# Order of the first loads, of x's high and low parts, and of the statistic of x in a two-layer decoder trunk

## The chip, the cores and the metric

The kernel runs on one core of one Trainium2 chip. The metric is the device time of one launch in microseconds (us), as the median of several runs.

## What is computed

Two layers of a decoder trunk on x of 512 tokens and 1024 features, in float32. Cut to what matters here:

```python
def rms_norm(x, gain):
    y = x * rsqrt(mean(x * x, axis=-1) + 1e-6)
    return y * gain

for l in range(2):
    h = rms_norm(x, attn_norm[l])
    x = x + token_mix(h, ...)        # proj = h @ w_in[l], then GLA, DSA and MLA heads, then @ w_out[l]
    h = rms_norm(x, mlp_norm[l])
    x = x + square(relu(h @ w_up[l])) @ w_down[l]
```

## The kernel before

x lies transposed in SBUF, eight blocks `x[:, k]` of 128 features by 512 tokens. Every large product is made of three float32r matmuls per block of 128: the stationary weights and the moving activations are each split into a high part (rounded to float32r) and a low part (the rest), and low x high, high x high and high x low are added in PSUM. For the weights, ScalarE writes the high part `wh` (line 870), VectorE or GpSimd the low part `wl` (line 1132 or 425). For x with its gain, ScalarE writes `xgh` (line 877) and VectorE `xgl` (line 1141).

The weights come as a stream of blocks, 128 x 1024 floats (512 KB), called units. Two buffers `raw`, `wh` and `wl` turn by turn hold them: SyncE loads the next raw block (line 388) when the low part of the block two before is written. Unit u+2 is split by ScalarE once TensorE has finished unit u. Units 0 and 1 are the indexer's queries (`iq0`, `iq1`), unit 2 is `small` (some latent, key and rotary columns), units 3 to 5 are `dv` (token-major values), then follow the other columns of w_in, 24 units in all, then w_out and the MLP.

The factor 1/rms of x is not multiplied into x. It is applied to the products instead: GpSimd adds the squares of the eight blocks into `lnb` (`sum_square`, lines 406 and 409; the squares are ScalarE's, line 880, in two buffers, so that square k waits for sum k-2). TensorE multiplies `lnb` by ones, which sums over the partitions (`total`, line 528, into bank name `xstat`), ScalarE makes `rb` = exp(-0.5 ln(.)) of it (lines 931 and 934), and VectorE multiplies the results of the units by `rb` (line 1168). Four transposes turn `rb` into one column per block of tokens (`rcol`, line 586), used as a scale for the token-major units.

The order on each engine is written out by hand. An engine waits on semaphores: `xh_ready` and `xl_ready` count the high and low parts of x, `hi_ready` and `lo_ready` those of the weights, `sq_ready` and `sq_summed` the squares and sums, `rb_ready` the factor. The table `USES` fixes which of the eight PSUM banks each result takes, and in which order the results follow one another in a bank.

Ahead of the loop over layers, ScalarE issues the loads of the gains and of the eight blocks of x, GpSimd those of the constants `con` (1200.5 KB) and the other parameters `par` (768 KB). ScalarE then splits units 0 and 1, and for each block of x writes the high part and the square. VectorE writes the low parts of units 0 and 1 and then those of x; ahead of the loop it also waits for constants and parameters. In the loop, VectorE begins with a wait for `rb_ready` and only then writes the low part of unit 2, evacuates unit 0, and so on:

```python
                vec.wait_ge(*rb_ready.at(l, 0))
...
                for u in range(N_IN):
                    if u not in POOL_LOW:
                        low_part(u % 2, hi_ready.at(l, u + AHEAD))
                    tasks(u)
```

For layer 1 the high parts, low parts, squares and sums of x are made at the end of layer 0, block by block, as the last MLP products are added; only the loop's body, from unit 0 on, is common to both layers.

Of the kernel before, what the change touches and what calls it, by code (L numbers as in the profile page):

```python
# [23 lines left out]
KB = D // P  # L24
# [35 lines left out]
G_ATTN, G_MLP, G_BIAS, G_GLA, G_DQ, G_DK, G_DSA, G_QLAT, G_KVLAT, G_MQ, G_MK, G_MLA = (  # L60
    0, 8, 16, 18, 22, 23, 24, 26, 28, 29, 30, 31)
# [60 lines left out]
def part_of(j):  # L122
# [4 lines left out]


USES = (
    [("iq0", 0), ("xstat", 6), ("iq1", 1), ("rcol", 7), ("small", 0),  # L130
     ("dv0", 4), ("dv1", 5), ("dv2", 6), ("dv3", 7), ("cq", 1), ("glr", 6)]
    + [(f"rel{i}", 2 + i % 2) for i in range(3 * IDX_H)]
# [70 lines left out]
def build_trunk(nc, x_in, stream, params, consts, out):  # L203
    with ExitStack() as ctx:
# [6 lines left out]
        def place(name, shape, dt=F32, at=None):  # L211
            words = int(np.prod(shape[1:]))
            off = cursor[0] if at is None else at
            if at is None:
                cursor[0] += (4 * words + 31) // 32 * 32
                assert cursor[0] <= base + 207 * 1024, (name, cursor[0] - base)
            t = nc.alloc_sbuf_tensor_at(name, list(shape), dt, offset=off)
            return t, off

        x, _ = place("x", [P, KB, T])  # L220
        xgh, xh0 = place("xgh", [P, KB, T], F32R)
# [47 lines left out]
        rcol, _ = place("rcol", [P, TB])  # L269
# [24 lines left out]
        def gain(c, lo=0, hi=P):  # L294
            return par[lo:hi, c:c + 1]
# [3 lines left out]
        def S(name, per=1, start=0):  # L299
            return Sem(ctx, nc, name, per, start)  # L300

        x_loaded = [ctx.enter_context(nc.semaphore(f"x_loaded{d}")) for d in range(KB)]
# [5 lines left out]
        hi_ready = S("hi_ready", N_UNIT)  # L308
# [57 lines left out]
        def alone(eng):  # L366


            eng.sem_inc(passed, 1)
# [12 lines left out]
        @block.sync  # L382
        def _(sp):
            with sp.Fori(0, (DEPTH * N_UNIT + AHEAD) // 2) as i:
                for s in range(2):

                    sp.wait_ge(lo_ready.sem, 2 * i + (s + 1))
                    sp.dma_start(raw[:, s], stream[2 * i + s]).then_inc(raw_loaded[s], 16)
            for d in range(KB):

                sp.wait_ge(*x_ready.at(DEPTH, d - KB))
                sp.dma_start(out[:, d], x[:, d]).then_inc(out_stored, 16)
            sp.wait_ge(out_stored, 16 * KB)


        @block.gpsimd
        def _(pool):
            pool.memset(ones[:], 1.0).then_inc(ones_ready.sem, 1)

            def sum_square(l, half, k):  # L400

                e = half * KB + k
                pool.wait_ge(*sq_ready.at(l, e))
                if k == 0:
                    alone(pool)
                    op = pool.tensor_copy(lnb[:], sqb[:, k % 2])
                else:
                    pool.wait_ge(*sq_summed.at(l, e - 1))
                    op = pool.tensor_tensor(lnb[:], lnb[:], sqb[:, k % 2], ALU.add)
                op.then_inc(sq_summed.sem, 1)  # L410

            pool.dma_start(con[:], consts).then_inc(const_loaded, 16)
            pool.dma_start(par[:, W_GATE:N_PAR], params[0][:, W_GATE:N_PAR]).then_inc(par_loaded, 16)
            for k in range(KB):
                sum_square(0, 0, k)
            with pool.Fori(0, DEPTH) as l:

                pool.wait_ge(*x_ready.at(l, -1))
                alone(pool)
                pool.memset(ikp[:], 0.0).then_inc(zeroed.sem, 1)  # L420
                pool.memset(gqp[:], 0.0).then_inc(zeroed.sem, 1)
                pool.wait_ge(*lo_ready.at(l, POOL_LOW[0] + AHEAD - 1))
                for u in POOL_LOW:
                    pool.wait_ge(*hi_ready.at(l, u + AHEAD))
                    pool.tensor_tensor(wl[:, u % 2], raw[:, u % 2], wh[:, u % 2], ALU.subtract)\  # L425
                        .then_inc(lo_ready.sem, 1)
                    if u == 7:
                        pool.wait_ge(*B.filled(l, "rel23"))
                        alone(pool)
                        pool.memset(sct[:], 0.0).then_inc(zeroed.sem, 1)  # L430
                    if u == 19:
                        pool.wait_ge(*B.filled(l, "mv1"))
                        alone(pool)
                    if u in (19, 21):
                        pool.memset(ke[:, (u - 19) // 2], 0.0).then_inc(zeroed.sem, 1)
                for k in range(KB):
                    sum_square(l, 1, k)

                pool.wait_ge(*xl_ready.at(l, 2 * KB - 1))
                pool.dma_start(par[:], params[l + 1]).then_inc(par_loaded, 16)  # L440

                def add_share(g, d):

                    pool.wait_ge(dn_freed[d % 2].sem, l * 16 + g * 4 + (d // 2 + 2))
                    pool.tensor_tensor(x[:, d], x[:, d], rsb[:, d % 2], ALU.add).then_inc(x_ready.sem, 1)  # L445

                with pool.Fori(0, GROUPS - 1) as g:
                    for d in range(KB):
                        add_share(g, d)
                for d in range(KB):  # L450
                    add_share(GROUPS - 1, d)
                    if d >= 1:
                        sum_square(l + 1, 0, d - 1)
                sum_square(l + 1, 0, KB - 1)
# [3 lines left out]
        def _(pe):  # L458
# [58 lines left out]
            with pe.Fori(0, DEPTH) as l:  # L517
# [4 lines left out]
                def unit(u, before=None):  # L522
                    feature_unit(l, u, UNITS[u], xgh, xgl, before=before)

                def total(name, half):
                    pe.wait_ge(*sq_summed.at(l, half * KB + KB - 1))
                    pe.wait_ge(*B.vacant(l, name))
                    pe.matmul(B[name][:], ones[:], lnb[:], start=True, stop=True).then_inc(*B.on_fill(name))
# [47 lines left out]
                pe.wait_ge(*dn_freed[0].at(l, -1))  # L576
                alone(pe)
                unit(0, before=x_part)
                total("xstat", 0)
                pe.wait_ge(*dn_freed[1].at(l, -1))  # L580
                alone(pe)
                unit(1)
                pe.wait_ge(*rb_ready.at(l, 0))
                pe.wait_ge(*B.vacant(l, "rcol"))
                for tb in range(TB):
                    m = pe.transpose(B["rcol"][:, tb * P:(tb + 1) * P], rb[:, tb * P:(tb + 1) * P], ident)
                m.then_inc(*B.on_fill("rcol"))
                unit(2)
                token_units(l, 3, DV_BLOCKS, DVW, "dv")
                unit(6)  # L590
                pe.wait_ge(*B.freed(l, "dv1"))
# [268 lines left out]
        @block.scalar  # L860
        def _(act):
            act.dma_start(par[:, 0:W_GATE], params[0][:, 0:W_GATE]).then_inc(gains_loaded, 16)
            for d in range(KB):
                act.dma_start(x[:, d], x_in[:, d]).then_inc(x_loaded[d], 16)
            act.wait_ge(*ones_ready.at(0, 0))

            def split(s, loads):

                act.wait_ge(raw_loaded[s], 16 * loads)
                act.activation(wh[:, s], raw[:, s], ACT.Copy).then_inc(hi_ready.sem, 1)  # L870
# [1 line left out]

            act.preload_act_table_set("natural_log_exp_and_others")

            def gained(l, half, k, dst, g):

                act.activation(dst[:, k], x[:, k], ACT.Copy, scale=gain(g + k)).then_inc(xh_ready.sem, 1)
                if k >= 2:
                    act.wait_ge(*sq_summed.at(l, half * KB + k - 2))
                act.activation(sqb[:, k % 2], x[:, k], ACT.Square).then_inc(sq_ready.sem, 1)  # L880

            split(0, 1)
            split(1, 1)
            act.wait_ge(gains_loaded, 16)
            for k in range(KB):
                act.wait_ge(x_loaded[k], 16)
                gained(0, 0, k, xgh, G_ATTN)
            act.wait_ge(const_loaded, 16)
            with act.Fori(0, DEPTH) as l:
                links = [0]  # L890
# [232 lines left out]
        def _(vec):  # L1123
# [5 lines left out]
            def low_part(s, hi_wait):  # L1129

                vec.wait_ge(*hi_wait)
                vec.tensor_tensor(wl[:, s], raw[:, s], wh[:, s], ALU.subtract).then_inc(lo_ready.sem, 1)  # L1132

            low_part(0, hi_ready.at(0, 0))
            low_part(1, hi_ready.at(0, 1))
            vec.sem_inc(x_ready.sem, x_ready.start)

            def gained_low(l, half, k, dst_h, dst_l, g):

                vec.wait_ge(*xh_ready.at(l, half * KB + k))  # L1140
                vec.scalar_tensor_tensor(dst_l[:, k], x[:, k], gain(g + k), dst_h[:, k],  # L1141
                                         ALU.mult, ALU.subtract).then_inc(xl_ready.sem, 1)

            vec.wait_ge(gains_loaded, 16)
            for k in range(KB):
                vec.wait_ge(x_loaded[k], 16)
                gained_low(0, 0, k, xgh, xgl, G_ATTN)
            vec.wait_ge(const_loaded, 16)
            vec.wait_ge(par_loaded, 16)
            with vec.Fori(0, DEPTH) as l:  # L1150
# [486 lines left out]
```

## Time and profile before

| | |
|---|---|
| median of 3 runs | 1358.93 us (1358.61 to 1363.98) |
| the profiled execution's own time | 1362.79 us |
| its span | 1361.1 us |
| TensorE matmul (PE) busy | 1305.0 us, 96% |
| VectorE (DVE) busy | 812.4 us, 60% |
| ScalarE (ACT) busy | 548.3 us, 40% |
| GpSimd (POOL) busy | 252.3 us, 19% |
| HBM read | 107.46 MB |

All times in the rows are microseconds from the span's start, and those of a single instruction, where so marked, nanoseconds. PE is TensorE's matmul, DVE VectorE, ACT ScalarE, POOL GpSimd, SP SyncE. Matmuls overlap in the pipeline, so a row's duration is longer than the step to the next one; the step from start to start tells the rate. In the chain of waits each piece ends where the next begins.

### The profile page before, as it was taken

Reading aid. Unit: us, or ns where it says so; the run is one execution under the profiler, and the core shown is the slowest. Engines: PE = TensorE matmul, PEld = TensorE weight load, DVE = VectorE, ACT = ScalarE, POOL = GpSimd, SP = SyncE. Lnnn points to the kernel's source line nnn. Section 1 sums busy time; section 2 is a strip of 40 time slices with the busy share of each in tenths; the row PEclk is TensorE's granted clock in tenths of the full one; section 3 lists DMA queues with packets and bytes.
Section 4 is the critical chain, followed back from the end, with each engine's and each line's share of the span. In section 5 each row is a group of like instructions: output and inputs, shape, how many; then the busy total and the mean of one; then the engine's idle time right before and its main releaser. Section 6 shows DMA issues by size and latency. Waiting matters only on the chain.

```text
span 1361.1 us, 19335 instructions
## 1 busy us (share of the span) xinstructions
PE 1305.0 (96%) x5952; PEld 997.3 (73%) x5952; DVE 812.4 (60%) x1252; ACT 548.3 (40%) x875; POOL 252.3 (19%) x159
## 2 busy tenths in 40 slices
PE   4999999889999999999999999998999999999997
PEld 3755577568888888888885656874788888888886
DVE  4568887744454454544755888967345544445448
ACT  4465344744322313323434644357343232242334
POOL 5022231002011020110530322400020201102016
PEclk9999999989999999999999999999999999999999
DMA  5211121002332222322321111200132322232233
GB/s 199 94 32 63 47 78 47 1 16 95 114 104 97 93 92 95 105 92 92 107 81 62 63 47 62 94 1 1 47 117 98 102 92 93 92 103 97 92 102 129
DMA packets 31025, 110.35 MB, mean 81 GB/s; under 512 B 3568, under 2 KB 3568, under 8 KB 30832
## 3 DMA queue, kind: packets, MB, share of 16 engines
q1 hardware_dynamic: 29088, 103.82, 22.9%
q0 software_dynamic: 576, 3.63, 0.7%
q10 hardware_dynamic: 1296, 2.12, 0.5%
q8 instruction: 30, 0.49, 0.1%
q14 instruction: 35, 0.29, 0.1%
HBM read 107.46 MB, written 2.10 MB: 80 GB/s over the span
## 4 chain that ended last, share of the span: by engine, by line
PE 91%; DVE 3%; issue 2%; ACT 2%; POOL 1%; DMA 1%; DVEq 0%; ACTq 0%; SPq 0%; POOLq 0%
PE bank L816 17%; PE bank L815 17%; PE bank L817 17%; PE bank L477 6%; PE bank L479 6%; PE bank L478 6%; PE bank L511 2%; PE bank L603 2%; PE bank L499 2%; PE bank L500 2%; PE bank L498 2%; PE bank L704 1%; PE bank L731 1%; PE bank L716 1%; PE bank L688 1%
## 5 line engine op out<-in xcount | busy, mean ns | idle before, releaser
L870 ACT ACTIVATE wh<-raw 128x1024 fp32r<-128x1024 f32 x194 | 204.8, 1056 | 396.4 <-PE bank L817 239.0
L1132 DVE TENSOR_TENSOR wl<-raw,wh 128x1024 fp32r<-128x1024 f32 x158 | 247.0, 1563 | 96.1 <-ACT wh L870 88.5
L815 PE MATMUL bank<-hh,wl 128*128 128x512 f32 x512 | 200.0, 391 | 0.0
L815 PE MATMUL bank<-xmh,wl 128*128 128x512 f32 x512 | 199.3, 389 | 0.0
L817 PE MATMUL bank<-xml,wh 128*128 128x512 f32 x512 | 199.2, 389 | 0.0
L817 PE MATMUL bank<-hl,wh 128*128 128x512 f32 x512 | 199.2, 389 | 0.0
L816 PE MATMUL bank<-xmh,wh 128*128 128x512 f32 x512 | 199.2, 389 | 0.0
L816 PE MATMUL bank<-hh,wh 128*128 128x512 f32 x512 | 199.2, 389 | 0.0
L445 POOL TENSOR_TENSOR x<-x,rsb 128x512 f32<-128x512 f32 x64 | 86.7, 1355 | 578.2 <-DVE rsb L1496 578.2
L477 PE MATMUL bank<-xgh,wl 128*128 128x512 f32 x368 | 151.1, 411 | 24.0 <-DVE xgl L1141 18.4
L1485 DVE TENSOR_TENSOR sqb<-tf 128x512 f32<-128x512 f32 x64 | 44.3, 692 | 181.4 <-ACT hh L1103 181.4
L479 PE MATMUL bank<-xgl,wh 128*128 128x512 f32 x368 | 144.7, 393 | 0.0
L478 PE MATMUL bank<-xgh,wh 128*128 128x512 f32 x368 | 144.5, 393 | 0.0
L425 POOL TENSOR_TENSOR wl<-raw,wh 128x1024 fp32r<-128x1024 f32 x36 | 85.8, 2382 | 280.9 <-ACT wh L870 280.9
L1101 ACT ACTIVATE tf<-bank 128x512 f32<-128x512 f32 x64 | 38.4, 600 | 204.4 <-PE bank L817 204.4
L1496 DVE TENSOR_TENSOR rsb<-bank,rb 128x512 f32<-128x512 f32 x64 | 44.3, 691 | 119.1 <-PE bank L817 115.4
L477 PEld LDWEIGHTS bank<-xgh,wl 128*128 128x128 f32 x368 | 69.8, 190 | 57.1 <-DVE xgl L1141 21.9
L815 PEld LDWEIGHTS bank<-hh,wl 128*128 128x128 f32 x512 | 96.1, 188 | 20.5 <-issue 0.5
L815 PEld LDWEIGHTS bank<-xmh,wl 128*128 128x128 f32 x512 | 96.1, 188 | 20.5 <-DVE xml L1141 0.4
L816 PEld LDWEIGHTS bank<-hh,wh 128*128 128x128 f32 x512 | 96.1, 188 | 20.3 <-issue 0.5
L817 PEld LDWEIGHTS bank<-hl,wh 128*128 128x128 f32 x512 | 96.1, 188 | 19.9
L817 PEld LDWEIGHTS bank<-xml,wh 128*128 128x128 f32 x512 | 96.1, 188 | 19.9
(186 smaller groups left out, 1862.6 us busy)
## 6 DMA issues: line engine op xcount, KB each, us to landing
raw<-in_stream SPq DMA_DIRECT2D x194, 512.0 KB, 3.3
x<-in_x ACTq DMA_DIRECT2D x8, 256.0 KB, 12.8
out_y<-x SPq DMA_DIRECT2D x8, 256.0 KB, 4.1
par<-in_params POOLq DMA_DIRECT2D x2, 788.0 KB, 4.7
con<-in_consts POOLq DMA_DIRECT2D x1, 1200.5 KB, 9.7
par<-in_params POOLq DMA_DIRECT2D x1, 768.0 KB, 11.6
par<-in_params ACTq DMA_DIRECT2D x1, 20.0 KB, 2.5
```

The source lines that it names most:

```text
L425: pool.tensor_tensor(wl[:, u % 2], raw[:, u % 2], wh[:, u % 2], ALU.subtract)\
L445: pool.tensor_tensor(x[:, d], x[:, d], rsb[:, d % 2], ALU.add).then_inc(x_ready.sem, 1)
L477: pe.matmul(bank[:], wk_l, act_h[:, k], start=(n == 0), stop=False)
L478: pe.matmul(bank[:], wk_h, act_h[:, k], start=False, stop=False)
L479: m = pe.matmul(bank[:], wk_h, act_l[:, k], start=False, stop=last)
L815: pe.matmul(B.t[s][:], wl[:, s, n_block(k)], src_h[:, k], start=(k == 0), stop=False)
L816: pe.matmul(B.t[s][:], wh[:, s, n_block(k)], src_h[:, k], start=False, stop=False)
L817: m = pe.matmul(B.t[s][:], wh[:, s, n_block(k)], src_l[:, k], start=False, stop=(k == KB - 1))
L870: act.activation(wh[:, s], raw[:, s], ACT.Copy).then_inc(hi_ready.sem, 1)
L1132: vec.tensor_tensor(wl[:, s], raw[:, s], wh[:, s], ALU.subtract).then_inc(lo_ready.sem, 1)
L1485: vec.tensor_tensor(sqb[:, s], tf[:, s], tf[:, s], ALU.mult).then_inc(hid_ready.sem, 1)
L1496: vec.tensor_tensor(rsb[:, s], B.t[s][:], rb[:], ALU.mult).then_inc(dn_freed[s].sem, 1)
```

## The change

Loads of x: ScalarE issues blocks 0, 2, 4, 6; GpSimd issues blocks 1, 3, 5, 7, waits until blocks 6 and 7 have landed, and then issues constants and parameters. ScalarE splits unit 0, writes all eight high parts of x, splits unit 1, and then makes the eight squares. VectorE writes the low part of unit 0, the eight low parts of x, and then the low part of unit 1. In the loop, TensorE's `total("xstat", 0)` goes from behind unit 0 to behind unit 1, the transposes of `rb` from ahead of unit 2 to behind it, and `small` (unit 2) takes bank 2 instead of bank 0.

```diff
 USES = (
-    [("iq0", 0), ("xstat", 6), ("iq1", 1), ("rcol", 7), ("small", 0),
+    [("iq0", 0), ("iq1", 1), ("xstat", 6), ("small", 2), ("rcol", 7),
...
+            for d in range(1, KB, 2):
+                pool.dma_start(x[:, d], x_in[:, d]).then_inc(x_loaded[d], 16)
+            for d in (KB - 2, KB - 1):
+                pool.wait_ge(x_loaded[d], 16)
             pool.dma_start(con[:], consts).then_inc(const_loaded, 16)
...
                 unit(0, before=x_part)
-                total("xstat", 0)
                 pe.wait_ge(*dn_freed[1].at(l, -1))
                 alone(pe)
                 unit(1)
+                total("xstat", 0)
+                unit(2)
                 pe.wait_ge(*rb_ready.at(l, 0))
                 pe.wait_ge(*B.vacant(l, "rcol"))
                 for tb in range(TB):
                     m = pe.transpose(B["rcol"][:, tb * P:(tb + 1) * P], rb[:, tb * P:(tb + 1) * P], ident)
                 m.then_inc(*B.on_fill("rcol"))
-                unit(2)
...
-            for d in range(KB):
+            for d in range(0, KB, 2):
                 act.dma_start(x[:, d], x_in[:, d]).then_inc(x_loaded[d], 16)
...
             split(0, 1)
-            split(1, 1)
             act.wait_ge(gains_loaded, 16)
             for k in range(KB):
                 act.wait_ge(x_loaded[k], 16)
-                gained(0, 0, k, xgh, G_ATTN)
+                gained_high(k, xgh, G_ATTN)
+            split(1, 1)
+            for k in range(KB):
+                squared(0, 0, k)
...
             low_part(0, hi_ready.at(0, 0))
-            low_part(1, hi_ready.at(0, 1))
...
             for k in range(KB):
                 vec.wait_ge(x_loaded[k], 16)
                 gained_low(0, 0, k, xgh, xgl, G_ATTN)
+            low_part(1, hi_ready.at(0, 1))
```

`gained_high` is the high part's line of `gained`, `squared` its wait and square; elsewhere `gained` calls both in the old order.

TensorE at the end of unit 0 and the start of unit 1, before (`xgh` and `xgl` are x's parts, `wh` and `wl` the weights', `lnb` the sum of squares):

```order
L479 MATMUL bank<-xgl,wh 128x512
L527 ISA [waits sq_summed]
L528 MATMUL bank<-lnb,ones 128x512 [waits bank6_freed]
L461 REGISTER_ALU [waits down_freed1]
L469 ISA [waits lo_ready]
L477 MATMUL bank<-xgh,wl 128x512 [waits bank1_freed]
L478 MATMUL bank<-xgh,wh 128x512
```

TensorE at the end of unit 1 and the start of unit 2, now:

```order
L483 MATMUL bank<-xgl,wh 128x512
L531 ISA [waits sq_summed]
L532 MATMUL bank<-lnb,ones 128x512 [waits bank6_freed]
L465 REGISTER_ALU
L473 ISA [waits lo_ready]
L481 MATMUL bank<-xgh,wl 128x512 [waits bank2_freed]
L482 MATMUL bank<-xgh,wh 128x512
```

The wait for the sum and the statistic's matmul moved from between units 0 and 1 to between units 1 and 2.

ScalarE ahead of the loop, before:

```order
L870 ACTIVATE wh<-raw 128x1024 [waits raw_loaded0]
L870 ACTIVATE wh<-raw 128x1024 [waits raw_loaded1]
L877 ACTIVATE xgh<-x,par 128x512 [waits x_loaded0,gains_loaded]
L880 ACTIVATE sqb<-x 128x512
L877 ACTIVATE xgh<-x,par 128x512 [waits x_loaded1]
L880 ACTIVATE sqb<-x 128x512
L877 ACTIVATE xgh<-x,par 128x512 [waits x_loaded2]
L880 ACTIVATE sqb<-x 128x512 [waits sq_summed]
```

ScalarE at the last high parts of x, now:

```order
L881 ACTIVATE xgh<-x,par 128x512 [waits x_loaded5]
L881 ACTIVATE xgh<-x,par 128x512 [waits x_loaded6]
L881 ACTIVATE xgh<-x,par 128x512 [waits x_loaded7]
L874 ACTIVATE wh<-raw 128x1024 [waits raw_loaded1]
L887 ACTIVATE sqb<-x 128x512 x2
L887 ACTIVATE sqb<-x 128x512 [waits sq_summed] x6
```

The first square stood behind the first high part; it now stands behind all eight and behind the split of unit 1.

## Rows read from the trace of the kernel before

**Rows 1.** The page: busy time, share of the span, instructions of each engine.
```profile
PE 1305.0 (96%) x5952; PEld 997.3 (73%) x5952; DVE 812.4 (60%) x1252; ACT 548.3 (40%) x875; POOL 252.3 (19%) x159
```

**Rows 2.** Chain of waits, layer 0's start: start us, us, what.
```profile
13.86 1.09 POOL lnb L406
...
25.24 1.55 POOL lnb L409
26.91 1.12 PE bank L528 x2
...
33.94 0.23 PE bank L477
```

**Rows 3.** Timeline of ScalarE, layer 0's start: start us, us, engine, line, operation.
```profile
1.30 4.64 ACTq L864 DMA_DIRECT2D x<-in_x  x8
...
11.49 1.06 ACT L870 ACTIVATE wh<-raw 128x1024 fp32r<-128x1024 f32 x1 [3.17 <-DMA raw<-in_stream]
...
13.07 0.61 ACT L880 ACTIVATE sqb<-x 128x512 f32<-128x512 f32 x1
...
28.07 0.69 ACT L931 ACTIVATE rb<-bank,con 128x512 f32<-128x512 f32 x1 [0.22 <-PE bank L528]
```

**Rows 4.** VectorE: low parts of x, ns min/median/max; one low part of weights.
```profile
L1141 DVE SCALAR_TENSOR_TENSOR xgl<-x,par,xgh x8: 747/1766/1775, 13.7 to 23.9; 128x512 fp32r<-128x512 f32 x8
...
29.56 1.23 DVE L1132 TENSOR_TENSOR wl<-raw,wh 128x1024 fp32r<-128x1024 f32 x1 [3.92 <-ACT rb L934]
```

**Rows 5.** Timeline of GpSimd, layer 0's start.
```profile
15.10 11.69 POOL L409 TENSOR_TENSOR lnb<-lnb,sqb 128x512 f32<-128x512 f32 x7 [0.16 <-POOL lnb L406]
```

**Rows 6.** Timeline of TensorE, layer 0's start.
```profile
14.53 0.80 PE L477 MATMUL bank<-xgh,wl 128*128 128x512 f32 x1 [14.53 <-DVE xgl L1141]
...
15.97 0.63 PE L477 MATMUL bank<-xgh,wl 128*128 128x512 f32 x1
```

**Rows 7.** DMA: queues to 10 us; landing: parameters, first raw, x; windows, last column GB/s.
```profile
q0 software_dynamic: 126, 1.21, 29.5%
q1 hardware_dynamic: 257, 0.99, 29.1%
q10 hardware_dynamic: 395, 0.50, 19.3%
...
par<-in_params POOLq DMA_DIRECT2D x1, 768.0 KB, 11.6
...
DMA to landing us min/median/max: 3.9/3.9/3.9
...
DMA to landing us min/median/max: 5.0/12.8/13.4
...
0.00:11.10 11.10, 0.00 (x0) 0.00 (x0) 1.22 (x1) 2.34 (x2) 1.63 (x7) 1.00 0.80 284
0.00:12.50 12.50, 0.00 (x0) 0.00 (x0) 1.22 (x1) 3.35 (x4) 1.63 (x7) 1.00 0.83 300
```

**Rows 8.** Chain of waits, layer 1's start: start us, us, what.
```profile
692.18 0.50 PE bank L477
...
693.14 0.86 PE bank L528 x2
...
699.49 0.44 PE bank L586 x4
```

**Rows 9.** Timeline of TensorE behind two gaps of 2.41 us (end of attention, both layers).
```profile
302.01 0.80 PE L477 MATMUL bank<-xgh,wl 128*128 128x512 f32 x1 [2.41 <-DVE x L1478]
...
304.73 0.52 PE L477 MATMUL bank<-xgh,wl 128*128 128x512 f32 x1
...
972.16 0.50 PE L477 MATMUL bank<-xgh,wl 128*128 128x512 f32 x1 [2.41 <-DVE x L1478]
```

**Rows 10.** Timeline of GpSimd and VectorE where neither works beside the other.
```profile
307.39 1.34 POOL L409 TENSOR_TENSOR lnb<-lnb,sqb 128x512 f32<-128x512 f32 x1 [3.39 <-ACT sqb L880]
...
302.74 0.75 DVE L1141 SCALAR_TENSOR_TENSOR xml<-x,par,xmh 128x512 fp32r<-128x512 f32 x1 [0.79 <-ACT xmh L877]
```

More of the change, by code:

```diff
@@ L873, in _, with gained_high, squared @@
             act.preload_act_table_set("natural_log_exp_and_others")
-            def gained(l, half, k, dst, g):
+            def gained_high(k, dst, g):
                 act.activation(dst[:, k], x[:, k], ACT.Copy, scale=gain(g + k)).then_inc(xh_ready.sem, 1)
+            def squared(l, half, k):
                 if k >= 2:
@@ L880, in gained @@
                 act.activation(sqb[:, k % 2], x[:, k], ACT.Square).then_inc(sq_ready.sem, 1)
+            def gained(l, half, k, dst, g):
+                gained_high(k, dst, g)
+                squared(l, half, k)
             split(0, 1)
-            split(1, 1)
             act.wait_ge(gains_loaded, 16)
```

## The prediction

> **What bounds the kernel now.** I read the page first: TensorE is busy for 1305.0 of 1361.1 us [rows 1], so a change counts only by what it adds to or takes from TensorE's 56 us of gaps, and it touches two places: the start of layer 0, and the start of layer 1, where the same loop body runs again. The rest of the order is as before.
>
> In the chain of waits of layer 0's start [rows 2], the chain leaves the DMAs at 12.5 us and then runs through GpSimd's sum of squares: a copy at 13.86, seven additions from 15.10 [rows 5], the last from 25.24 to 26.8, and from there over the statistic (matmul of line 528) into unit 1 and unit 2. So the eight squares' sum, one link each 1.69 us ((25.24 - 15.10) / 6), is the limit, and not the loads. ScalarE's timeline [rows 3] says why the sum begins at 13.86: the split of unit 1's weights waits for its DMA until 11.49, then come the first high part and, at 13.07, the first square. VectorE's low parts of x [rows 4] take from 13.7 to 25.6, since they follow the squares' rhythm; the matmuls of unit 0 wait for them and start at 14.53 [rows 6].
>
> In layer 1 [rows 8] the sum is ready when unit 0 ends: the statistic follows unit 0 at once (693.14), unit 1 follows it (694.00), the transposes (699.49) and unit 2 (699.93) follow without a gap. Square root, its use on VectorE and unit 2's low part all lie under unit 1.
>
> **The change, term by term.** (1) The statistic behind unit 1 takes that cover away, in both layers. VectorE waits for the statistic's result (rb) before it makes unit 2's low part, and now unit 1 is over by then. The price, from layer 0's rows: the statistic's matmuls end at 26.91 + 1.12 = 28.03 [rows 2], Ln starts at 28.07 [rows 3], the low part, behind Ln and Exp, starts at 29.56 and takes 1.23 [rows 4], so it is ready 2.76 us after the matmuls' end. TensorE follows 0.06 later, and its first matmul after a wait takes 0.50 and not 0.23 [rows 8]. The four transposes (0.44), which wait for the same result, come behind unit 2 at their old price. In layer 1 unit 0 ends at 693.14, unit 1 takes 5.49 and the statistic 0.86, as now in the other order: 699.49. Unit 2's first matmul ends at 699.49 + 2.76 + 0.06 + 0.50 = 702.81 instead of 700.16, and with the transposes behind it the value units start **3.1 us later** (2.65 + 0.44). Nothing ahead of unit 1 gives this back, as the sum was ready there. The raw weights of units 4 and 5 are asked for later by as much; the first raw block took 3.9 us to land, beside the other loads [rows 7]; from about 702.3 that is 706.2, and their split comes after unit 2 at 708.1, so they stay hidden.
>
> (2) The clock behind that wait. TensorE's first matmuls, nine of them, start 0.43 us apart, which is the 1.2 GHz level (from 14.53 to 15.97 are the fill of 0.59 and two such steps [rows 6]); later ones 0.23, the 2.4 GHz level [rows 2]. After a gap of 2.41 us six matmuls, from 302.01 to 304.73, were at 0.43; after an equal gap the one at 972.16 already took 0.50 and not 0.80, and none was at 0.43 [rows 9]. The new gap is 2.8 us. Ends: nothing, and nine steps of 0.20, 1.8 us. The nearest rows say 6 x 0.20 = 1.2 once in two; I take 0.6.
>
> (3) Layer 0, when x is there. ScalarE issues four blocks instead of eight, 0.58 us each, and is through at 3.6 instead of 5.9 [rows 3]. The first weights land at 1.20 + 3.9 = 5.1 [rows 7], the split ends at 6.2, and eight high parts of 0.61 would be done at 11.1. But x must have landed. In the first 10 us GpSimd's queue (constants, parameters) moved 1.21 MB, SP's 0.99 and ScalarE's (x) only 0.50 [rows 7]; the last x, issued at 5.3 (5.94 less 0.6), took 13.4 and landed at 18.7. Now x has two queues and no constants against it. x and two weight blocks are 3.15 MB, with the third weight block, asked for at about 7.5, it is 3.67 MB. The DMAs had moved 11.1 x 284 = 3.15 MB by 11.1 us and 12.5 x 300 = 3.75 MB by 12.5 [rows 7]. So the last block of x lands between 11.1 and 12.5; I take 12.5, as the queues share. The highs end at 13.2, the second split at 14.2, the first square at 14.8: **0.9 us later than now** for GpSimd.
>
> (4) The sum itself. Beside the low parts an addition takes 1.56 and VectorE's low part 1.77; apart they take 1.34 and 0.75 [rows 2, 4, 10]. Now the low parts of x follow the highs and end at about 14.0, before the sum, and only the low part of unit 1's weights (14.35 to 15.6) meets the copy. The Trainium skill, "SBUF — State Buffer", Who interferes with whom, says that a VectorE instruction with two SBUF inputs and a GpSimd one that reads SBUF exclude one another wholly; by that rule the copy starts at 15.6, is shorter as it then runs alone, and the sum ends a few tenths later than below. I go by the row of the copy beside a low part, 1.09 [rows 2]: 14.85 to 15.94. Seven additions at 1.34 + 0.14 between them (1.69 less 1.55, rows 2) make 10.3: **the sum ends at 26.2, against 26.8**. Squares (0.61 each) keep ahead of it.
>
> (5) TensorE in layer 0. Unit 0 starts near 8.3 and ends by 14.8; unit 1 waits for its low part (15.6) and ends at 21.1, 12.4 us earlier than now. This is the change's visible effect, but TensorE then idles 5 us for the sum. After that I take 1.2 GHz: statistic from 26.27, 1.12 + 2 x 0.43 = 1.98, to 28.25. Unit 2 from 31.07: 0.80 for the first as at 14.53, eight steps of 0.43, fifteen of 0.229: 38.7, and 39.2 with the transposes. Now the value units start at 39.43 (33.94 + 5.49) [rows 2]. Gain **0.3 us**.
>
> (6) Costs taken at nothing: constants and parameters, issued at about 12.5 and done near 20, are wanted by ScalarE after its squares (about 24) and by VectorE before unit 2 (29); if the sum were three times shorter this cover would be gone. GpSimd's issues of x and its two waits end before its first square. Bank 2 instead of 0 for unit 2 is free long before. High parts ahead of squares: inside (3).
>
> Sum: + 3.1 + 0.6 - 0.3 = **+3.4 us**. The profiled execution took 1362.79 us, so it would be 1366.2; its own runs' median is 1358.93, 3.9 lower, and I give 1358.93 + 3.4 = **1362.3**. A measurement of this kernel can tell about 0.5%, 6.8 us, from no change; the three runs themselves lie 5.4 apart. So I forecast no difference that can be told, with a lean to slower.
>
> **Rivals.** *The early start pays.* x lands at 11.1, the sum ends 1.4 earlier, and TensorE stays at 2.4 GHz (statistic 0.86 less, unit 2 less by 0.30 + 8 x 0.20 = 1.9), no slow matmul in layer 1. Layer 0 gains 0.3 + 1.4 + 0.9 + 1.9 = 4.5, layer 1 loses 3.1: -1.4, 1357.5. For it: the equal gap of 2.41 us that cost no clock. Against: idle of 5 us, and no row in which the clock held over it. Chance 0.2, of which half for the whole of it and half for a part (near 1360).
>
> *GpSimd's queue is late (slower).* Half of x goes through the queue that took 11.6 us for the parameters [rows 7]. Its fourth block is issued at about 3.3; if it takes 11.6 it lands at 14.9, 2.4 later than in (3), and sum, statistic and unit 2 follow one for one: +5.8, 1364.7; if it takes the 13.4 of x today, 16.7, +7.6, 1366.5. It decides from a landing at 15.9 on, where the loss passes 6.8 us. Against: those transfers shared with 6 MB, and these go ahead of 2 MB of them. Chance 0.15.
>
> *The clock falls at both gaps.* Nine matmuls at 0.43 behind layer 1's gap are 1.8 instead of 0.6: +4.6, 1363.5. The Trainium skill, "TensorE: Matmul & The Clock Gate", What's actually happening, has the array throttled by default and released by activity, so that an idle stretch brings half rate back; the row at 302.01 agrees and the one at 972.16 [rows 9] does not. Chance 0.15.
>
> *The start was not the limit it seems:* another part of the program moves by more than the start, such as the clock in the attention part. Nothing in the order points there; 0.05.
>
> **How the numbers follow.** Forecast 0.45 (1361 to 1364, by the 0.6 and by x's landing at 11.1 to 12.5), early start 0.2, late queue 0.15, clock 0.15, other 0.05. Range 1358.0 to 1366.5: below it half of the full early start, above it what is beyond the worst queue. Slower by over 0.5% (above 1365.7): half of the late queue, 0.07, and 0.01 of other. Faster by over 0.5%: 0.02. Same: 0.90.
>
> **What would show it.** In layer 1 of the new profile the statistic at about 698.6 plus any offset, a gap of about 2.8 us in TensorE before unit 2, ended by VectorE's low part, transposes behind unit 2. In layer 0: first matmul near 8.3, unit 1 over near 21, additions 1.34 long, the last ending near 26.2, value units starting near 39.2. I am wrong if the last addition ends before 24 or after 28, if layer 1's gap is under 2 us, or if units 4 and 5 wait for raw weights.

## The result, and the profile after

The changed kernel took 1367.59 us (median of 5, 1365.0 to 1370.23) against 1359.22 us for the kernel before in the same comparison: ratio 1.0045, 95% interval 1.0026 to 1.0065. In a second comparison, with twelve runs of the changed kernel, it took 1366.51 against 1360.89: ratio 1.0038, interval 1.0025 to 1.0052. So it is slower, by 5 to 6 us as the ratios have it, just inside half a per cent, and both intervals exclude no change. (The medians alone stand 8.4 and 5.6 us apart.) The profiled execution took 1370.23 us, with a span of 1368.5, 7.4 us above the profiled execution of before.

TensorE in layer 0 of the changed kernel, from the last matmul of unit 1 on: start us, us, and in brackets idle time before it and what ended it. Line 532 is the statistic (line 528 of before), lines 481 to 483 are 477 to 479.

```profile
22.86 0.39 PE L483 MATMUL bank<-xgl,wh 128*128 128x512 f32 x1
27.96 2.07 PE L532 MATMUL bank<-lnb,ones 128*128 128x512 f32 x2 [4.71 <-POOL lnb L409]
32.91 0.79 PE L481 MATMUL bank<-xgh,wl 128*128 128x512 f32 x1 [2.88 <-DVE wl L1146]
33.49 0.63 PE L482 MATMUL bank<-xgh,wh 128*128 128x512 f32 x1
...
39.04 0.40 PE L483 MATMUL bank<-xgl,wh 128*128 128x512 f32 x1
...
41.36 0.60 PE L591 MATMUL bank<-con,rb 128*128 128x128 f32 x4
41.72 0.37 PE L502 MATMUL bank<-wh,xgl 128*128 128x280 f32 x1
```

The reader sees both gaps that the prediction named: 4.71 us for the sum, then 2.88 for VectorE's low part of unit 2. From 33.49 to 39.04 lie thirteen steps of 0.43 us, the 1.2 GHz level. Unit 1 is over at about 23.1; before, unit 1 and the transposes behind it were over by 33.94, where unit 2 is already under way [rows 2]. Yet the value units begin at 41.72, where before they did at 39.27.

The engines on which the sum hangs. First the timeline of ScalarE in the changed kernel (881 is the high part, 874 the split, 887 the square):

```profile
13.85 1.34 ACT L881 ACTIVATE xgh<-x,par 128x512 fp32r<-128x512 f32 x2 [0.46 <-DMA x<-in_x]
15.09 1.05 ACT L874 ACTIVATE wh<-raw 128x1024 fp32r<-128x1024 f32 x1
16.04 1.14 ACT L887 ACTIVATE sqb<-x 128x512 f32<-128x512 f32 x2
```

And the timeline of its GpSimd (416 is the load of the constants, 406 and 409 are the sum):

```profile
14.11 0.53 POOL L416 DMA_DIRECT2D con<-in_consts  x1 [10.38 <-DMA x<-in_x]
...
16.83 1.03 POOL L406 COPY lnb<-sqb 128x512 f32<-128x512 f32 x1 [1.66 <-ACT sqb L887]
18.02 9.81 POOL L409 TENSOR_TENSOR lnb<-lnb,sqb 128x512 f32<-128x512 f32 x7 [0.15 <-POOL lnb L406]
```

The sum starts 3.0 us later than before (16.83 against 13.86, [rows 2]) and takes 11.0 us instead of 12.9 (the seven additions 9.81 instead of 11.69, [rows 5]), because VectorE's low parts no longer run beside it. It ends 1.0 us later: 27.8.

The chain of waits at layer 1's start, which answers to [rows 8]:

```profile
694.60 0.50 PE bank L481
...
701.02 0.87 PE bank L532 x2
701.92 0.70 ACT rb L945
702.64 0.64 ACT rb L948
703.40 1.24 DVE wl L1146
704.75 0.79 PE bank L481
705.54 0.43 PE bank L482
```

What was under unit 1 is now the chain itself: Ln, Exp, low part, then unit 2.

The difference of the two profiled executions can be put together from four stretches of TensorE's timeline (here for all kernels of this study; "half" counts the matmuls 0.43 us apart, so at 1.2 GHz, in layer 1's stretch behind its gap; "rest" is what is left of the span):

```
kernel                    value units  from there to   last wait of unit 0  half  rest   span
                          in layer 0   that last wait  to value units, l. 1
before                    39.27        652.91          13.08                0     655.84 1361.1
changed                   41.72        652.88          17.63                6     656.27 1368.5
changed, second profile   40.80        652.94          16.06                0     653.30 1363.1
a statistic only          41.68        651.97          18.98                13    654.37 1367.0
b start only              42.08        653.21          13.07                0     656.34 1364.7
c low part ahead          36.12        655.02          12.96                0     653.40 1357.5
d x on one queue          39.59        653.64          16.07                0     653.10 1362.4
f filled gap              38.82        652.92          16.06                0     654.50 1362.3
g = c and d               33.52        658.31          12.97                0     652.00 1356.8
h = a and c               38.46        651.80          12.95                0     652.59 1355.8
i raw block behind x      43.30        655.84          16.09                0     653.37 1368.6
j squares between         36.74        657.26          13.08                0     652.92 1360.0
k = j on one queue        37.19        653.35          13.07                0     655.59 1359.2
```

Changed less before: 2.45 in layer 0's start, 4.55 in layer 1's, 0.4 in the two long stretches together: 7.4 us. The long stretches hold work that the change does not touch. From one profiled execution to the next the first of them, from 651.80 to 658.31, varies by 6.5 us, and it goes with the granted clock from 215 to 230 us, in the attention part: 0.66 in g and j (658.31 and 657.26), 0.89 in c and i (655.02 and 655.84), 1.00 in the nine others (651.80 to 653.64). Executions of one kernel with a lower mean granted clock take longer (the changed kernel: 1365.0 us at 0.991, 1370.23 at 0.986).

### The profile page after: what moved, and what is told of

Read it like the earlier page. It is cut to its first block, busy times and chain, and to the rows that moved or that the text cites. A ratio compares the mean times of both kernels' runs of the same rounds, so it can differ in the third digit from the quotient of the medians.

```text
span 1368.5 us, 19196 instructions
## 1 busy us (share of the span) xinstructions
PE 1311.7 (96%) x5952; PEld 1000.8 (73%) x5952; DVE 807.0 (59%) x1252; ACT 549.2 (40%) x875; POOL 250.4 (18%) x163
## 4 chain that ended last, share of the span: by engine, by line
PE 90%; DVE 3%; ACT 2%; issue 2%; DMA 1%; POOL 1%; DVEq 0%; ACTq 0%; POOLq 0%
PE bank L820 17%; PE bank L819 17%; PE bank L821 17%; PE bank L481 6%; PE bank L483 6%; PE bank L482 6%; PE bank L515 3%; PE bank L607 2%; PE bank L503 2%; PE bank L504 2%; PE bank L502 2%; PE bank L708 1%; PE bank L735 1%; PE bank L720 1%; PE bank L692 1%
## 5 line engine op out<-in xcount | busy, mean ns | idle before, releaser
L481 PEld LDWEIGHTS bank<-xgh,wl 128*128 128x128 f32 x368 | 70.7, 192 | 55.2 <-issue 23.1
```

Source lines behind the costliest of these rows:

```text
L481: pe.matmul(bank[:], wk_l, act_h[:, k], start=(n == 0), stop=False)
```

## Experiments

All ratios are to the kernel before on the same chip. Its median was 1361.45 for a to d, 1360.89 for the changed kernel's second comparison and f to h, and 1360.77 for i to k. Runs of different groups are best set against each other by their ratios.

### a: the statistic's place alone

The kernel before, with only TensorE's sequence and the table of banks of the change.

```diff
                 unit(0, before=x_part)
-                total("xstat", 0)
...
                 unit(1)
+                total("xstat", 0)
+                unit(2)
...
-                unit(2)
```

> The kernel before with one part of the change: the statistic behind unit 1, the transposes behind unit 2, unit 2 in bank 2. Loads and the order of high parts and squares as before. Theory (the statistic's new place makes unit 2 wait for its own low part, in both layers): a gap of about 2.8 us in TensorE before unit 2 in each layer, + 2.6 us in layer 0 and + 3.1 in layer 1, and up to 1.8 us more behind each gap if the clock is at 1.2 GHz there: 1364.9 to 1368.5, likely 1366. Rival (the start-up loads are what costs): within 1 us of the kernel before, 1359.

1369.98 us, ratio 1.0054, interval 1.0035 to 1.0074. The time lies above the expected 1364.9 to 1368.5, but so did the kernel before above the 1359 that it was added to; by the ratio the loss is 7.4 us, where 7 was the likely value. The gap is there in both layers, here layer 0:

```profile
31.86 1.02 PE L528 MATMUL bank<-lnb,ones 128*128 128x512 f32 x2
35.76 0.49 PE L477 MATMUL bank<-xgh,wl 128*128 128x512 f32 x1 [2.88 <-DVE wl L1132]
```

Layer 0 loses 2.4 us, with no half-rate matmul behind the gap. In layer 1 the stretch takes 18.98 instead of 13.08 us: 3.0 as in every run with this gap, and 2.9 for matmuls at half rate:

```profile
703.82 0.79 PE L477 MATMUL bank<-xgh,wl 128*128 128x512 f32 x1 [2.87 <-DVE wl L1132]
704.40 0.63 PE L478 MATMUL bank<-xgh,wh 128*128 128x512 f32 x1
704.83 0.63 PE L479 MATMUL bank<-xgl,wh 128*128 128x512 f32 x1
```

The rival, the loads, falls for this part: none of them was changed here.

### b: the start-up alone

```diff
                 unit(0, before=x_part)
+                total("xstat", 0)
...
                 unit(1)
-                total("xstat", 0)
-                unit(2)
...
+                unit(2)
```

> The changed kernel with the statistic back behind unit 0 and the transposes ahead of unit 2: only loads and the order of split, high parts and squares are changed. Layer 1 should be as in the kernel before. In layer 0 the sum ends at 27.8 as in the changed kernel (26.8 before) and TensorE idles from 17.6 to 28. Theory: + 1.0 us for the sum, + 0.9 for the statistic at half rate and + 2 to 2.8 for unit 1 at half rate: 1363. If the clock did not matter: 1360. Rival (start-up loads cost all): 1367.

1364.02 us, ratio 1.0013, interval 0.9997 to 1.003. The time is near the expected 1363, but that is luck: a loss of about 4 us had been expected, and it is 1.8 by the ratio, not clear of no change, and 2.8 in the profile. Layer 1's stretch is 13.07, as before. In layer 0:

```profile
27.84 2.07 PE L532 MATMUL bank<-lnb,ones 128*128 128x512 f32 x2 [10.72 <-POOL lnb L409]
28.92 1.42 PE L481 MATMUL bank<-xgh,wl 128*128 128x512 f32 x1
30.13 0.63 PE L482 MATMUL bank<-xgh,wh 128*128 128x512 f32 x1
```

Early loads and high parts ahead of squares bring unit 0 forward, and TensorE idles 10.72 us, since the sum ends no earlier. The statistic then takes 2.07 us instead of 1.12, unit 1's first matmul is slow and four steps behind it are at half rate (not the ten to fourteen of the expected 2 to 2.8 us), and the value units start 2.8 us later than before. So neither half of the change pays by itself in layer 0.

### c: unit 2's low part ahead of the wait for rb

```diff
+                low_part(0, hi_ready.at(l, AHEAD))
                 vec.wait_ge(*rb_ready.at(l, 0))
...
-                    if u not in POOL_LOW:
+                    if u not in POOL_LOW and u > 0:
```

> The changed kernel, but VectorE writes the low part of unit 2 ahead of its wait for rb. Theory (the gap before unit 2 is this dependency): no gap before unit 2 in either layer; value units start 3 to 3.5 us earlier in layer 0 (the clock is low there anyway) and 3.1 + 1.2 = 4.3 earlier in layer 1, - 7.5 us: about 1360. Rival (unit 2 would wait for something else, its bank or raw weights): less than 2 us gained.

1358.83 us, ratio 0.9984, interval 0.9968 to 1.0001: 7.7 us below the changed kernel's 1366.51 (7.3 by the ratios), as the theory said (7.5). The 2.88 us are gone in both layers; the value units start at 36.12 in layer 0, 5.6 us earlier than in the changed kernel's first profile and 4.7 than in its second, and layer 1's stretch is 12.96. In layer 0 this is more than the 3 to 3.5 expected, as four half-rate steps are left of the thirteen and eight of those two profiles. The gap was this one dependency, and no other wait took its place.

### d: all of x on ScalarE's queue

```diff
-            for d in range(1, KB, 2):
-                pool.dma_start(x[:, d], x_in[:, d]).then_inc(x_loaded[d], 16)
...
-            for d in range(0, KB, 2):
+            for d in range(KB):
                 act.dma_start(x[:, d], x_in[:, d]).then_inc(x_loaded[d], 16)
```

> The changed kernel with all eight blocks of x issued by ScalarE as before; GpSimd still waits for blocks 6 and 7 before constants and parameters. Theory (bytes ahead of x decide, not the queue): last block lands within 1 us of the changed kernel's 14.2 and the time within 1 us of 1367.6. Rival (GpSimd's queue is late): last block lands at 12.5 or before, time 1.5 to 2.5 us lower. Third: one queue gets a smaller share beside the raw blocks, x lands 1 to 3 us later, 1368.5 to 1370.5.

1363.13 us, ratio 1.0009, interval 0.9996 to 1.0023: 3.4 us below the changed kernel's 1366.51 (3.9 by the ratios). x landed earlier on one queue, at 12.3, as the rival had it, so the theory's "within 1 us" is wrong:

```profile
12.97 0.69 POOL L414 DMA_DIRECT2D con<-in_consts  x1 [11.89 <-DMA x<-in_x]
```

But it was not GpSimd's queue that was late in the changed kernel. There its last two blocks, issued at 2.7 and 3.2, took 8.2 and 9.0 us, to 10.9 and 12.2. ScalarE's last, issued at 2.7, took 11.1, to 13.8. In the first 10 us x had moved 0.70 + 0.79 MB on two queues and 1.54 on one, the same. What differs is the third raw block: with four issues less in its queue, ScalarE splits unit 0 at 4.85 instead of 6.99, VectorE writes its low part, and SyncE asks for the next raw block at 7.3 instead of 9.5, ahead of the last of x. Run i tests this.

### The changed kernel again, and f: the gap filled

The first is the changed kernel, unedited. The second adds eight matmuls behind the statistic, of x's high part by itself, whose result nothing uses:

```diff
                 total("xstat", 0)
+                pe.wait_ge(*B.vacant(l, "rel1"))
+                for i in range(8):
+                    pe.matmul(B["rel1"][:], xgh[:, 0, 0:P], xgh[:, 0], start=True, stop=True)
```

> The changed kernel itself, beside the next three. Theory: 6 to 8 us slower than the kernel before of the same call; layer 0's value units 2.4 us later than there, layer 1's start 3.0 us longer plus 0 to 2.8 by the clock.

> The changed kernel with eight more matmuls of 512 columns (x's high part by itself, into bank 3, their result used by nothing) behind the statistic, in the gap before unit 2. They take 1.8 us at 2.4 GHz and 3.4 at 1.2 GHz, so in layer 0 they may hold unit 2 back by 0.6. Theory (half of the cost behind the gap is the clock): no matmul of unit 2 at 0.43 steps in layer 1, and fewer than the 14 of now in layer 0; 1 to 3 us faster than the changed kernel. Rival (the clock falls by itself, whatever the gap): slow matmuls in layer 1 still in about half of the executions, time equal within 1 us.

The changed kernel: 1366.51 us, ratio 1.0038, so 5.2 us slower and not the 6 to 8 expected. Its profile has no half-rate matmul behind layer 1's gap, where the first had six:

```profile
703.89 0.49 PE L481 MATMUL bank<-xgh,wl 128*128 128x512 f32 x1 [2.87 <-DVE wl L1146]
704.22 0.40 PE L482 MATMUL bank<-xgh,wh 128*128 128x512 f32 x1
```

With the gap filled: 1363.93 us, ratio 1.0015, interval 0.9999 to 1.0032, 2.6 us less than the changed kernel beside it. The two intervals overlap by 0.0007 (about 1 us), so the sum of the effect is less sure than its place, which the profile shows. TensorE in layer 0:

```profile
27.96 2.07 PE L532 MATMUL bank<-lnb,ones 128*128 128x512 f32 x2 [4.54 <-POOL lnb L409]
29.04 4.14 PE L589 MATMUL bank<-xgh 128*128 128x512 f32 x8
33.02 0.39 PE L481 MATMUL bank<-xgh,wl 128*128 128x512 f32 x1
33.25 0.39 PE L482 MATMUL bank<-xgh,wh 128*128 128x512 f32 x1
```

In layer 0 unit 2 starts 0.1 us later and runs at 0.23 from its first matmul on; the value units start at 38.82 instead of 41.72 or 40.80. Against these two profiles that puts a price on the clock behind the two gaps of layer 0: 2.0 to 2.9 us. For layer 1 this profile decides nothing, since one of two profiles without the filling also had none at half rate.

### g: both repairs

c and d together.

> The changed kernel with both repairs: unit 2's low part ahead of the wait for rb, and all of x on ScalarE's queue. Theory (the two costs add): layer 0's value units at 36.12 - 1.6 = 34.5 and layer 1 as before: 1.6 us below the run with the low part ahead, and 4 to 5 below the kernel before. Rival (TensorE's idle, now shorter, is refilled by another wait): value units not before 36.

1356.67 us, ratio 0.9968, interval 0.9946 to 0.9989: the fastest of the study, and clear of the kernel before, by about 4 us. The value units start at 33.52, 5.75 us ahead of before and 1.0 earlier than the theory's 34.5; the statistic took 1.12 us here, behind a gap of 3.10, and not 1.75 as in c. The profiled execution does not show all of this in its span: the stretch behind is 658.31 us instead of 652.91, most of it in the attention part, where the granted clock from 215 to 230 us was 0.66 here and 1.00 in the kernel before. The windows view of TensorE in g; columns: stretch us, its length, busy us (instructions), granted clock, DMA share, GB/s:

```profile
215.00:230.00 15.00, 14.31 (x74) 0.66 0.00 1
```

The same window of the kernel before:

```profile
215.00:230.00 15.00, 12.87 (x124) 1.00 0.11 37
```

### h: statistic and low part moved, start-up as before

The edits of a and c on the kernel before.

> The kernel before with the statistic behind unit 1 and unit 2's low part ahead of the wait for rb; loads and start order as before. Theory (the place of the statistic costs nothing once that part does not wait for it): within 1.5 us of the kernel before, value units near 39.0 in layer 0, layer 1's start as long as before (13.1 from the last wait of unit 0). Rival (the statistic's place costs by itself): 2 us or more slower.

1360.03 us, ratio 0.999, interval 0.9973 to 1.0007. The place behind unit 1 costs nothing that can be told once unit 2's low part does not wait for rb. In layer 0 it even starts the value units 0.8 us earlier than before, since the statistic stands behind unit 1, at 31.76, and no longer behind unit 0.

### i: the third raw block behind x

```diff
+            for d in (KB - 2, KB - 1):
+                vec.wait_ge(x_loaded[d], 16)
             low_part(0, hi_ready.at(0, 0))
```

> The changed kernel, but VectorE waits for blocks 6 and 7 of x before it writes the low part of unit 0, so that the third raw block is asked for behind x and not at 7.3; x stays on two queues. Theory (x lands at 13.8 on two queues and at 12.3 on one because the third raw block goes ahead of its last part, not because of the queue): last block by 12.4, GpSimd's issue of the constants at 12.6 instead of 14.1, value units of layer 0 1.5 us earlier than in the changed kernel, near 1365. Rival (two queues share worse): landing stays at 13.5 or later, time as the changed kernel's, 1366.5.

The landing is as expected: ScalarE's last block, issued at 2.7, took 9.9 us, to 12.6, on two queues, and GpSimd issued the constants at 12.91 instead of 14.11. So the third raw block's place explains 1.2 us of the landing. It does not explain all of d's gain: the sum starts at 16.22 here, at 16.83 in the changed kernel and at 14.71 in d. On two queues the blocks between land later, the third at 10.3 and the fifth at 12.0 us (10.1 and 12.0 in the changed kernel) against 9.0 and 10.3 on one, so that ScalarE has four high parts left at 12.0. Its timeline in i:

```profile
10.35 1.33 ACT L881 ACTIVATE xgh<-x,par 128x512 fp32r<-128x512 f32 x2 [1.54 <-DMA x<-in_x]
12.02 2.56 ACT L881 ACTIVATE xgh<-x,par 128x512 fp32r<-128x512 f32 x4 [0.34 <-DMA x<-in_x]
```

And in d, where it waits for no block:

```profile
7.96 5.11 ACT L879 ACTIVATE xgh<-x,par 128x512 fp32r<-128x512 f32 x8
```

That is 1.5 us at the end of the high parts (14.6 against 13.1). Whether any second queue would do this or GpSimd's alone, no run tells.

The time of i is not as expected: 1370.14 us, ratio 1.0053, interval 1.0031 to 1.0076. The edit did more than was meant. VectorE's low parts of x now start at 13.80 and run beside the sum:

```profile
12.91 0.53 POOL L416 DMA_DIRECT2D con<-in_consts  x1 [9.19 <-DMA x<-in_x]
13.44 0.54 POOL L417 DMA_DIRECT2D par<-in_params  x1
16.22 0.78 POOL L406 COPY lnb<-sqb 128x512 f32<-128x512 f32 x1 [2.24 <-ACT sqb L887]
17.16 11.66 POOL L409 TENSOR_TENSOR lnb<-lnb,sqb 128x512 f32<-128x512 f32 x7 [0.15 <-POOL lnb L406]
```

The additions take 11.66 us again, as before [rows 5], and units 0 and 1 end late, so that the statistic stands at 32.13. Its gain was a transfer's, its loss a contention that I had left out of the expectation.

### j and k: squares between the high parts

Early loads, statistic behind unit 0 as before, each square again behind its high part, unit 1's split and low part behind block 3; GpSimd adds four squares before it issues constants and parameters. k has all of x on ScalarE's queue.

```diff
+            for k in range(4):
+                sum_square(0, 0, k)
             for d in (KB - 2, KB - 1):
                 pool.wait_ge(x_loaded[d], 16)
...
-                gained_high(k, xgh, G_ATTN)
-            split(1, 1)
-            for k in range(KB):
-                squared(0, 0, k)
+                gained(0, 0, k, xgh, G_ATTN)
+                if k == 3:
+                    split(1, 1)
```

> The changed kernel's loads with the statistic back behind unit 0 and each square behind its high part, as before; unit 1's weights are split after block 3, and GpSimd adds four squares before it issues constants and parameters. Theory (the sum of squares is the limit of layer 0's start, and the high parts ahead of the squares gave away what the early loads bring): the first addition near 9, eight links of 1.7 us, the sum ends near 21 instead of 27.8, value units near 33.3 against 39.3 in the kernel before: 5 to 6 us faster than it. Rival (x arrives too slowly to be used): the sum ends at 25 or later, less than 2 us gained.

> The same with all of x on ScalarE's queue. Its issues hold ScalarE until 5.7 and the first split ends at 8.0, so the sum starts 1.5 us later than with two queues and ends near 22.5: 4 to 4.5 us faster than the kernel before. Rival (one queue is better here too, as without the split): faster than with two queues.

j: 1361.58 us, ratio 0.9995, interval 0.9977 to 1.0013. k: 1360.18 us, ratio 0.9989, interval 0.9972 to 1.0006. Both miss: no gain that can be told. The first half of the theory holds. The sum ended at 22.1 in j, 5.7 us earlier than in the changed kernel and 4.7 earlier than before, and at 23.1 in k. GpSimd's timeline in j:

```profile
7.95 0.67 POOL L406 COPY lnb<-sqb 128x512 f32<-128x512 f32 x1 [4.25 <-ACT sqb L889]
...
15.75 6.34 POOL L409 TENSOR_TENSOR lnb<-lnb,sqb 128x512 f32<-128x512 f32 x4
22.03 1.80 POOL L426 MEMSET ikp<- 128x2048 f32 x1
```

TensorE's timeline in j, statistic and transposes:

```profile
24.13 1.34 PE L534 MATMUL bank<-lnb,ones 128*128 128x512 f32 x2
...
30.81 0.60 PE L592 MATMUL bank<-con,rb 128*128 128x128 f32 x4
```

But now the sum is no longer the limit. Four low parts of x take 6.94 us beside it, the low part of unit 1 takes 2.13 instead of 1.23, unit 0 ends late, and the statistic starts at 24.13 without waiting for the sum. The value units start at 36.74, 2.5 us ahead of before instead of the 6 expected, and in j's profile the stretch behind is 4.4 us longer, again with a granted clock of 0.66 from 215 to 230 us. Why the clock is low there in the profiles of g and j was not found. An earlier start alone does not bring it: k starts its value units at 37.19 and h at 38.46, both ahead of before, with 1.00 in that window, and i, the latest of all, has 0.89. Whether j or k is the faster can't be told from their intervals.

## Why the prediction was right in kind and short in size

No difference of over half a per cent, with a lean to slower, was forecast, and the kernel is 0.4 to 0.5% slower. That this could not be told from no change was wrong: both intervals exclude it. By size, +3.4 us was forecast, and the comparisons gave +6.1 (interval 3.5 to 8.8) and +5.2 (3.4 to 7.1). On the 1358.93 us that the forecast started from, these are 1365.0 and 1364.1, inside the stated range; the medians themselves, 1367.59 and 1366.51, lie above its 1366.5 and at its edge. Layer 1 was right but for the clock. Layer 0 was wrong in sign, a loss of 2.45 or 1.5 us instead of a gain of 0.3; that it stayed small enough for the range is not the forecast's merit.

(1) *The statistic behind unit 1, + 3.1 us in layer 1.* Right. The gap was 2.87 us, the stretch 3.0 longer in the profiles without half-rate matmuls there (the second one, d, f, i). Run c shows that the dependency named, VectorE's wait for rb ahead of unit 2's low part, is the whole of it. Units 4 and 5 waited for no raw weights.

(2) *The clock behind it, + 0.6.* The changed kernel stayed inside the bounds, 0 and 1.8: six half-rate matmuls (1.6 us, with the slower first one) in one profile, none in the other. But a had thirteen (2.9 us) behind an equal gap, so the upper bound was too low.

(3) *x lands by 12.5.* This step failed. It landed at 13.8, 1.3 later. The high parts ended at 15.2 instead of 13.2, as block 6 landed last and two of them, not one, stood behind it (1.34 us). The sum began at 16.83 instead of 14.85. The third raw block had been counted, but the moved bytes of [rows 7] were taken as landed at once and at the old rate. In the first 10 us the DMAs moved 254 GB/s, not 270 [rows 7], and 3.69 MB were through at about 13.1, not 12.5; the last block's landing came another 0.7 later. Run i shows that the third raw block's place was worth 1.2 us of the last landing, but only 0.6 of the sum's start. Run d, on one queue, started the sum 2.1 us earlier. The forecast had looked at the last block alone, and on two queues the middle blocks landed later too.

(4) *The sum takes 11.35 us.* It took 11.0 (copy 1.03, seven additions 9.81); run i, where the low parts run beside it, gives the 11.66 back. The step's sum holds within 0.4 us. The Trainium skill, "SBUF — State Buffer", Who interferes with whom, would have the copy wait out the low part of unit 1's weights. The low part went from 16.17 for 1.23 us, its length without a neighbour, so to 17.40; the copy ran from 16.83 to 17.86 and took 1.03, where one beside nothing, before at 303.39, took 0.61. The copy's end, 0.46 behind the low part's, fits a copy that did most of its work after it. In d, too, the copy (14.71 for 1.50 us) ended 0.46 behind that low part (14.53 for 1.22). The rows of the kernel before do not show the two excluding one another wholly: there a link of the sum took 1.69 us with one addition and one low part of x in it, which apart take 1.34 and 0.75, 2.09 together [rows 2, 4, 10]. In i it is VectorE that lost: the same low part took 2.30 beside the additions. The sum's end, 27.8 instead of 26.2, is (3)'s 2.0 less 0.4.

(5) *TensorE in layer 0, a gain of 0.3.* This step failed too, and in the main by (3). It was a loss of 2.45. Against the 39.2 of the forecast's steps the value units start 2.5 later. Unit 2 begins 1.8 later (32.91 for 31.07): 1.7 by the statistic's start (27.96 for 26.27), 0.1 by the statistic (2.07 for 1.98) and 0.1 by the gap (2.88 for 2.82). From there it is 8.8 us instead of 8.1: 1.0 more by thirteen half-rate steps instead of eight (5 x 0.20), and 0.3 less, as the first matmul and the transposes were taken at 0.80 and 0.44 and their starts show 0.58 and 0.36. Besides, the 39.43 of the kernel before was added up from a chain, and its timeline has 39.27. In the second profile the loss was 1.5. Run f bears the clock's part out: in its profile the filled gap took 2.0 to 2.9 us out.

The last addition ended at 27.8, a little short of the 28 that the prediction named as the sign of being wrong.

Of the rivals, *the clock falls at both gaps* is what the first profile shows; in the second the clock fell in layer 0 alone, and in a in layer 1 alone. *GpSimd's queue is late* had the wrong mechanism, though x was late: ScalarE's last block landed last, and the middle blocks came late on both queues. *The early start pays* did not come: x landed later than either end of the forecast, and the clock fell in layer 0 in both profiles.

## What to carry to other kernels

When a small step such as a statistic is moved later to spare one wait, look for what reads its result ahead of work that does not need it: here a wait for rb stood ahead of the next weights' low part, and moving that one part in front of the wait turned a loss of 5 to 6 us into no loss. Bringing loads forward helped here only as far as the slowest chain followed: that was GpSimd's sum of squares, and putting the squares behind all high parts gave away what the loads brought. Cost a gap in TensorE as the gap plus the matmuls at half rate behind it, and let that term reach to the longest run of half-rate matmuls seen.

## What was not expected of the hardware

- With eight matmuls of no use in its gap of 2.88 us the changed kernel took 1363.93 us instead of 1366.51 (intervals that just overlap): in layer 0 the unit behind them ran at 2.4 GHz.
- The same gap of 2.9 us was followed by no, six or thirteen half-rate matmuls in different executions and kernels. Ahead of the statistic in layer 0 a gap of 2.42 us (d) was followed by half rate (2.07 us for the two matmuls) and one of 3.10 (g) was not (1.12).
- x's eight blocks moved 1.49 MB on two queues and 1.54 MB on one in the first 10 us, but on two queues two of them had landed by then (at 6.3 and 7.7 us) and on one four (6.3, 8.3, 9.0 and 9.6).
- The time of one kernel on its one core varies by about 10 us (the kernel before: 1358.10 to 1368.60 over 33 executions), and it goes with the mean granted clock: about 1.1 us for each 0.001 of it, by a line through all executions with each kernel's own mean taken out.
